# Two softmax attentions: queries biased, rotated and turned by halves, and output projections by head halves

## The chip, the cores and the metric

The kernel runs on one core of a Trainium2 chip. The time of a kernel is the device time of one launch in microseconds; the kernel before takes 1779.45 us, the median of three runs (1778.5 to 1780.82). Smaller is better.

## What is computed

Two transformer blocks of two layers each, 256 tokens by 1024 features, all in float32. In the order of the kernel the twelve stages are: ffn, sb (a stick-breaking attention), ffn, ffn, mla (multi-head latent attention), ffn, then mlstm, mlp, ple, swa (attention in a band of 128 keys, with a sink), mlp, ple. The change touches mla and swa. Cut to what matters here:

```python
def multi_head_latent_attention(h, positions, w_in, q_norm, w_uq, kv_norm, w_ukv, w_out):
    ...
        scores = jnp.where(mask, scores, -jnp.inf)
        p = jax.nn.softmax(scores, axis=-1).astype(v.dtype)
        return jnp.einsum('bhqk,bkhd->bqhd', p, v)
    ...
    return merge_blocks(o) @ w_out

def swa_sink_attention(x, pos, k_sh, v_sh, w_q, b_q, sinks, w_o, b_o):
    q = partial_rope((x @ w_q + b_q).reshape(B, S, A_Q_HEADS, A_HEAD_DIM), pos)
    ...
    m = jnp.maximum(jnp.max(scores, axis=-1), sink)
    e = jnp.exp(scores - m[..., None])
    probs = e / (jnp.sum(e, axis=-1) + jnp.exp(sink - m))[..., None]
    out = jnp.einsum('bnkgqs,bnskd->bnqkgd', probs.astype(x.dtype), vb).reshape(B, S, D_MODEL)
    return out @ w_o + b_o
```

Both have 16 heads. Behind mla comes x + rms_norm(m) and an ffn; behind swa a layer norm of ALPHA * x + mix and an mlp.

## The kernel before, in words

Every engine's program is written out by hand, with semaphores; nothing reorders it. Weights come in units of 1 MB (`STAGE_UNITS` says how many a stage has: 9 in mla, 10 in swa). A unit U+j of a stage is loaded by SP into one of two raw slots (`load`, L326), its high part is made by ScalarE (`split`, L1046: the wait is for the landing and for the unit four earlier to be done), its low part by VectorE (`split`, L1361), and TensorE then makes each product of three matmuls (L532 to L534: high by high, low by high, high by low). SP may load unit u only when the low part of unit u-2 has been made, since that frees the raw slot. The rows that a product turns round (`turned_high`, `turned_low`, 8 tiles of 128 features) are kept in the same two parts, from PSUM, by ScalarE and VectorE.

The head loop (`attention`, three functions of that name, one for each engine) goes over 16 heads. For a head TensorE makes scores (L786, L787), VectorE scales, masks and takes maxima (L1563 to L1571), ScalarE takes the exponential (L1237), TensorE turns the probabilities (L794), ScalarE copies them (L1230), and TensorE makes the values (L804 to L806) into `acc`, four banks that hold two 128-token tiles of 1024 features; `wk` is the other four banks. TensorE's order in step h is scores(h+2), turn_probs(h), values(h-1).

After the loop comes the output projection. `outputs(0)` (VectorE, behind head 11) divides the first 8 heads by their sums and `outputs(1)` the others, into `scratch_rows` (L1593). `turn_mixed` (TensorE, L544) turns all 16 tiles of it, `keep_mixed` keeps them (ScalarE L1080, VectorE L1388, four instructions each), and only then the 96 matmuls of the projection (units U+5 to U+8 in mla, U+6 to U+9 in swa, by column halves) start. Right behind `keep_mixed`, ScalarE and VectorE go on with `split_to(U + STAGE_UNITS[name] + 2)`: the last two units of the projection and the first two of the next stage. Only behind these four, in program order, stands what leaves the stage: `leave_rms` (L1057, L1425, L1428) after mla, `leave_norm` (L1762, L1766 and on) after swa, which must be through before TensorE can turn the new rows (L558, L560) and open the next stage.

At the entry of swa, the query rows of all 16 heads are made by two row products (`swa_stage`), biased by VectorE in two instructions of 1024 (L1743, L1744), rotated by GpSimd (first 128 tokens) and VectorE (the others, `rope`, L304 to L311), then turned by 32 transposes (L883) and copied out of PSUM by ScalarE (L1222) and VectorE (L1553) before the loop starts.

Of the kernel before, what the change touches and what calls it, by code (L numbers as in the profile page):

```python
# [91 lines left out]
def build(nc, a, out):  # L92
    ctx = ExitStack()
    with ctx:
# [220 lines left out]

        def diagonal(ap):
            return ap.rearrange("p (b n) -> p b n", n=P)[:, 0:3:2, :]
# [3 lines left out]
        def _(sp):  # L321
# [30 lines left out]

            def columns(U, w, col, n):
                w = col_units(w[:, col:col + n * GW])
                for j in range(n):
                    load(U + j, w[j], 8, GW)
# [10 lines left out]
            for s, (name, U, n) in enumerate(plan):  # L367
# [7 lines left out]
                if name == "mla":  # L375
# [7 lines left out]
                    quarters(U + 5, a["mla_w_out"][0])  # L383
# [7 lines left out]
                if name == "swa":  # L391
                    quarters(U, a["kv_w_2"], 0, 1)
                    quarters(U + 2, a["b_w_q_2"][0])
                    quarters(U + 6, a["b_w_o_2"][0])
# [15 lines left out]
        def _(pool):  # L410
# [65 lines left out]
            def swa_stage():  # L476
# [5 lines left out]
                pool.wait_ge(swa_s["rows_kept_v"], 2)  # L482
                rope(nc.gpsimd, order, swa_q[:, :, :, 0:ROPE2], sin2, cos2, ROPE2 // 2, 8192, [0]).then_inc(swa_s["roped"], 1)

            def vectors(upto):

                while sent[0] < min(upto, len(VECTORS)):
                    n = sent[0]
                    if n >= 3:
                        _, s, j = VECTORS[n - 3]  # L490
                        if STAGES[s] == "swa" and j < 2:
                            pool.wait_ge(*((swa_s["rows_kept_v"], 1), (swa_s["roped_v"], 1))[j])
# [32 lines left out]
        def _(pe):  # L525
# [12 lines left out]
            def turn_mixed(o):  # L538


                for t in range(T):
                    pe.wait_ge(mixed, T * o + t + 1)
# [5 lines left out]
                mix_fresh[0] = o  # L548

# [134 lines left out]

            def ffn(U, H, turn_second, between):
# [91 lines left out]
            def attention(sm, qT, kT, v):  # L777


                def scores(h):  # L780
                    s = wk[:, h % 2, :]
                    if h >= 2:
                        pe.wait_ge(sm["max_ready"], h - 1)
                    if sm is mla_s and h == MLA_COPIES[1][0]:
# [13 lines left out]
                def values(h):  # L798


                    pe.wait_ge(sm["probs_kept"], h + 1)
                    c = slice(h * HD, (h + 1) * HD)
# [7 lines left out]
                for h in range(HEADS):  # L810
# [3 lines left out]
                    if h:  # L814
                        values(h - 1)
                values(HEADS - 1)
# [7 lines left out]
            def mla_stage(U, turn_second):  # L824
# [49 lines left out]
                attention(mla_s, mla_qT, lambda h: mla_kT[:, h, :], lambda h, t: mla_v[:, t, h * HD:(h + 1) * HD])  # L874
# [77 lines left out]
            def swa_stage(U, turn_second):  # L952
# [5 lines left out]
                row_product(U + 4, lambda t, c: acc[:, t, BANK:D], halves=1)  # L958
                k = swa_kv[:, :, 0:KV_HEADS * HD].rearrange("p t (h w) -> p t h w", w=HD)
                pe.wait_ge(swa_s["roped"], 1)  # L960
                turn_heads(swa_s, 0, k, KV_HEADS, HD, 2)
                pe.wait_ge(swa_s["roped"], 2)
                pe.wait_ge(swa_s["roped_v"], 1)
                turn_heads(swa_s, 2, swa_q, HEADS, HD, 2)
                pe.wait_ge(swa_s["fill_a"], 5)
                pe.wait_ge(swa_s["fill_v"], 5)
                group = HEADS // KV_HEADS
                attention(swa_s, swa_qT, lambda h: swa_kT[:, h // group, :],
# [942 lines left out]
```

## Time and profile before

| what | value |
|---|---|
| median of 3 runs | 1779.45 us (1778.5 to 1780.82) |
| the profiled execution, its own time | 1777.46 us |
| its span | 1775.7 us |
| TensorE busy | 1680.2 us, 95% |
| VectorE busy | 961.9 us, 54% |
| ScalarE busy | 777.4 us, 44% |
| mean granted clock of TensorE | 0.958 of full |
| share of the chain that ended last | PE 82%, DVE 8%, DMA 4%, ACT 4% |

The span is what the trace covers; the execution's own time is 1.8 us longer. "PEclk" in a row is the granted clock of TensorE in that stretch: 1.00 is 2.4 GHz and 0.50 is 1.2 GHz. The chain follows the work that ended last back from step to step, so that an engine in it was what the end waited for at that moment. Times in the views count from the start of the span.

### The profile page before, as it was taken

What the parts mean: (1) busy time and instruction counts of PE and PEld (TensorE: products, weight loads), DVE (VectorE), ACT (ScalarE), POOL (GpSimd) and SP (SyncE); (2) the same over time, 40 slices, a digit from 0 to 9 for tenths busy, and PEclk for the clock granted to TensorE, in tenths of its full rate; (3) what the DMA queues carried; (4) which work ended last, traced back from release to release, by engine and by line L of the source; (5) the groups of instructions that cost most, each with busy time, mean ns of one, the idle gap of its engine ahead of it and who ended that gap; (6) DMA issues with size and microseconds to landing.
All of it is one profiled execution on the core that took longest, in us unless ns stands there. A gap on an engine that the chain in (4) does not pass through costs nothing.

```text
span 1775.7 us, 24258 instructions
## 1 busy us (share of the span) xinstructions
PE 1680.2 (95%) x10586; PEld 1518.0 (85%) x10586; DVE 961.9 (54%) x1022; ACT 777.4 (44%) x938; POOL 51.0 (3%) x120
## 2 busy tenths in 40 slices
PE   7999998999999999968999999898999889889998
PEld 7999897799999999857899988878998767789986
DVE  5544554454445544556654455565555664655556
ACT  5444534454435444536543444234444434344442
POOL 1000000100000000020000001000000010000000
PEclk9999998999999999989999998989999995799999
DMA  7655363046554655430465545345556440266652
GB/s 228 213 190 190 131 214 119 25 154 213 187 171 153 213 190 182 138 107 17 162 212 187 190 152 182 104 131 191 188 190 196 148 166 1 95 202 190 188 197 72
DMA packets 187720, 283.07 MB, mean 159 GB/s; under 512 B 5672, under 2 KB 142495, under 8 KB 187487
## 3 DMA queue, kind: packets, MB, share of 16 engines
q1 hardware_dynamic: 184702, 271.29, 46.3%
q0 software_dynamic: 2912, 10.24, 1.8%
q8 instruction: 83, 1.36, 0.3%
q14 instruction: 23, 0.18, 0.0%
HBM read 280.46 MB, written 1.05 MB: 159 GB/s over the span
## 4 chain that ended last, share of the span: by engine, by line
PE 82%; DVE 8%; DMA 4%; ACT 4%; issue 1%; POOL 1%; SPq 0%; DVEq 0%; ACTq 0%; POOLq 0%
PE wk L534 13%; PE wk L532 13%; PE wk L533 13%; PE acc L532 12%; PE acc L533 11%; PE acc L534 11%; DVE weights_low L1361 3%; ACT weights_high L1046 2%; PE wk L794 1%; PE wk L787 1%; DMA weights_raw<-ffn_w_in_dram 1%; DMA weights_raw<-mlp_w_up_dram 1%; DMA weights_raw<-mlp_w_down_dram 1%; PE wk L786 1%; PE wk L748 1%
## 5 line engine op out<-in xcount | busy, mean ns | idle before, releaser
L1361 DVE TENSOR_TENSOR weights_low<-weights_raw,weights_high 128x2048 fp32r<-128x2048 f32 x258 | 592.1, 2299 | 564.7 <-ACT weights_high L1046 564.7
L1046 ACT ACTIVATE weights_high<-weights_raw 128x2048 fp32r<-128x2048 f32 x258 | 492.7, 1912 | 263.3 <-PE acc L534 79.2
L532 PE MATMUL wk<-turned_high,weights_high 128*128 128x256 f32 x1936 | 548.2, 283 | 0.0
L534 PE MATMUL wk<-turned_high,weights_low 128*128 128x256 f32 x1936 | 547.8, 283 | 0.0
L533 PE MATMUL wk<-turned_low,weights_high 128*128 128x256 f32 x1936 | 547.8, 283 | 0.0
L532 PEld LDWEIGHTS wk<-turned_high,weights_high 128*128 128x128 f32 x1936 | 371.4, 192 | 3.1 <-issue 0.3
L533 PEld LDWEIGHTS wk<-turned_low,weights_high 128*128 128x128 f32 x1936 | 371.4, 192 | 2.5
L534 PEld LDWEIGHTS wk<-turned_high,weights_low 128*128 128x128 f32 x1936 | 371.4, 192 | 0.0
L532 PE MATMUL acc<-weights_high,hidden_high 128*128 128x512 f32 x616 | 243.0, 394 | 12.1 <-DVE hidden_low L1483 12.1
L533 PE MATMUL acc<-weights_low,hidden_high 128*128 128x512 f32 x616 | 242.0, 393 | 0.0
L534 PE MATMUL acc<-weights_high,hidden_low 128*128 128x512 f32 x616 | 241.2, 392 | 0.0
L532 PE MATMUL acc<-weights_high,turned_high 128*128 128x512 f32 (+2 forms) x556 | 203.3, 366 | 14.5 <-DVE turned_low L1379 5.5
L533 PE MATMUL acc<-weights_low,turned_high 128*128 128x512 f32 (+2 forms) x556 | 199.6, 359 | 0.0
L534 PE MATMUL acc<-weights_high,turned_low 128*128 128x512 f32 (+2 forms) x556 | 199.2, 358 | 0.0
L532 PEld LDWEIGHTS acc<-weights_high,hidden_high 128*128 128x128 f32 x616 | 117.0, 190 | 35.1 <-DVE hidden_low L1483 12.7
L1143 ACT ACTIVATE hidden_high<-hidden 128x512 fp32r<-128x512 f32 x68 | 43.0, 632 | 234.5 <-DVE hidden L1457 234.5
L534 PEld LDWEIGHTS acc<-weights_high,hidden_low 128*128 128x128 f32 x616 | 116.6, 189 | 25.0
L532 PEld LDWEIGHTS acc<-weights_high,turned_high 128*128 128x128 f32 x556 | 108.8, 196 | 34.2 <-issue 8.5
L533 PEld LDWEIGHTS acc<-weights_low,hidden_high 128*128 128x128 f32 x616 | 117.0, 190 | 21.8
L1140 ACT ACTIVATE hidden<-wk 128x512 f32<-128x512 f32 x68 | 40.6, 597 | 204.3 <-PE wk L534 204.2
L534 PEld LDWEIGHTS acc<-weights_high,turned_low 128*128 128x128 f32 x556 | 108.5, 195 | 14.5
L533 PEld LDWEIGHTS acc<-weights_low,turned_high 128*128 128x128 f32 x556 | 108.9, 196 | 13.5
(270 smaller groups left out, 1177.2 us busy)
## 6 DMA issues: line engine op xcount, KB each, us to landing
weights_raw<-ffn_w_in_dram SPq DMA_DIRECT2D x88, 1024.0 KB, 5.1
weights_raw<-ffn_w_out_dram SPq DMA_DIRECT2D x44, 1024.0 KB, 4.9
weights_raw<-mlp_w_up_dram SPq DMA_DIRECT2D x32, 1024.0 KB, 5.5
weights_raw<-mlp_w_down_dram SPq DMA_DIRECT2D x32, 1024.0 KB, 4.9
weights_raw<-sb_w_in_dram SPq DMA_DIRECT2D x12, 1024.0 KB, 5.1
weights_raw<-a_w_in_dram SPq DMA_DIRECT2D x12, 1024.0 KB, 5.1
weights_raw<-ple_w_gate_dram SPq DMA_DIRECT2D x8, 1024.0 KB, 5.0
weights_raw<-sb_w_out_dram SPq DMA_DIRECT2D x4, 1024.0 KB, 4.9
```

The lines of the kernel that those rows point to most:

```text
L532: nc.tensor.matmul(dst, lh, rh, start=first, stop=False)
L533: nc.tensor.matmul(dst, lh, rl, start=False, stop=False)
L534: return nc.tensor.matmul(dst, ll, rh, start=False, stop=last)
L748: nc.tensor.matmul(z[:, 0:S], neg_tri[:, :], sp[:, 0:S], start=False, stop=False, skip_group_check=True)
L786: nc.tensor.matmul(s[:, 0:P], qT[:, h, 0:P], kT(h)[:, 0:P], start=True, stop=True)
L787: nc.tensor.matmul(s[:, P:QB], qT[:, h, P:S], kT(h), start=True, stop=True).then_inc(sm["scores_ready"], 1)
L794: mm = nc.tensor.transpose(wk[:, 2 + h % 2, b * P:(b + 1) * P], hid[:, h % 3, b * P:(b + 1) * P], ident[:, :])
L1046: A(whi[:, u % RING, :], raw[:, u % RAW, :], ACT.Copy).then_inc(high_ready, 1)
L1140: A(hid[:, buffer, :], wk[:, bank, :], func).then_inc(act_ready, 1)
L1143: A(hTh[:, buffer].rearrange("p k s -> p (k s)"), hid[:, buffer, :], ACT.Copy).then_inc(hidden_high, 1)
L1361: V.tensor_tensor(wlo[:, u % RING, :], raw[:, u % RAW, :], whi[:, u % RING, :].bitcast(F32), ALU.subtract).then_inc(unit_ready, 1)
```

## The change

In both attentions the output projection is taken by halves of the heads. The first half of the mixed rows is turned inside the head loop, at h = 13 (`turn_half(name, 0)`, 8 transposes, into the part of `acc` whose values have been divided already), and kept behind head 14 on ScalarE and head 15 on VectorE. Then `out_product` makes unit 0 of the projection (first half of the heads, left columns), turns the second half (`turn_half(name, 1)`, 8 transposes), and goes on with the other three units. The weights of the projection are loaded by rows (`by_rows`) to match.

In swa the queries are biased, rotated and turned by halves too: the first 8 heads by VectorE before the loop, the last 8 rotated by GpSimd and turned inside the loop behind heads 4 and 5 (`turn_late`, two times 8 transposes), with one copy each by ScalarE and VectorE behind heads 5, 6 and 6, 7. The keys are turned between the two units of the second query product.

```diff
+            def by_rows(U, w):
+                w = quarter_units(w)
+                for h in range(2):
+                    for c in range(2):
+                        load(U + 2 * h + c, w[h, c], 4, BANK)
...
-                pool.wait_ge(swa_s["rows_kept_v"], 2)
-                rope(nc.gpsimd, order, swa_q[:, :, :, 0:ROPE2], sin2, cos2, ROPE2 // 2, 8192, [0]).then_inc(swa_s["roped"], 1)
+                pool.wait_ge(swa_s["rows_kept_v"], 3)
+                rope(nc.gpsimd, order, swa_q[:, :, 8:HEADS, 0:ROPE2], sin2, cos2, ROPE2 // 2, 8192).then_inc(swa_s["roped"], 1)
...
+            def turn_half(name, c):
+                for t in range(T):
+                    pe.wait_ge(mixed, MIXED_AT[name] + T * c + t + 1)
+                    for k in range(4 * c, 4 * c + 4):
+                        at = (k % 2) * S + t * P
+                        mm = nc.tensor.transpose(mix_bank(name, k // 2)[:, at:at + P], xn[:, t, k * P:(k + 1) * P],
+                                                 ident[:, :])
+                        if t == T - 1 and k % 2:
+                            mm.then_inc(mix_turned, 1)
...
+            def out_product(U, name, o):
+                mix_fresh[0] = o
+                for c in range(2):
+                    wait_unit(U + c)
+                    for t in range(T):
+                        mm = row_tile(U + c, acc[:, t, c * BANK:(c + 1) * BANK], 0, t, BANK)
+                    mm.then_inc(unit_done, 1)
+                    if c == 0:
+                        turn_half(name, 1)
+                for t in range(T):
+                    for c in range(2):
+                        if t == 0:
+                            wait_unit(U + 2 + c)
+                        mm = row_tile(U + 2 + c, acc[:, t, c * BANK:(c + 1) * BANK], 4, t, BANK)
...
+                def turn_late(i):
+                    if i == 0:
+                        pe.wait_ge(sm["roped"], 2)
+                    for b in range(2):
+                        if i:
+                            pe.wait_ge(sm["fill_v" if b else "fill_a"], 4)
+                        for e in range(2):
+                            for t in range(T):
+                                at = BANK + e * S + t * P
+                                mm = nc.tensor.transpose(acc[0:HD, b, at:at + P], swa_q[:, t, 8 + 4 * i + 2 * b + e, :],
+                                                         ident[:, :])
+                        mm.then_inc(sm["fill_ready"], 1)
...
                     if h:
                         values(h - 1)
+                    if late and h in (4, 5):
+                        turn_late(h - 4)
+                    if h == HEADS - 3:
+                        turn_half(name, 0)
...
+                    if h == HEADS - 2:
+                        keep_mixed(name, o, range(2))
...
             def swa_stage(U, outs, nv):
-                split_to(U + 7)
-                dve.wait_ge(unit_done, U + 6)
...
-                V.tensor_tensor(work[:, 0:D], acc[:, 0, :], vec[:, nv % 3, :], ALU.add).then_inc(swa_s["rows_kept_v"], 1)
-                chain.link(V.tensor_tensor(work[:, D:2 * D], acc[:, 1, :], vec[:, nv % 3, :], ALU.add))
...
+                keep_rows(0)
...
+                rope(V, chain, swa_q[:, :, 0:8, 0:ROPE2], sin2, cos2, ROPE2 // 2, 9216).then_inc(swa_s["roped_v"], 1)
+                split_to(U + 7)
+                keep_fills(swa_s, range(0, 2), 0, swa_kT, HD, 2)
+                keep_rows(1)
+                keep_fills(swa_s, range(2, 6), 0, swa_qT, HD, 2)
                 split_to(U + 8)
-                keep_fills(swa_s, range(0, 2), 0, swa_kT, HD, 2)
-                keep_fills(swa_s, range(2, 10), 0, swa_qT, HD, 2)
...
                 if name in ("mla", "mlstm", "swa"):
-                    keep_mixed(outs)
+                    keep_mixed(name, outs, range(0 if name == "mlstm" else 2, KD // 2))
```

How the order moves. First ScalarE at the exit of mla, from the last exponential to the table load of `leave_rms`; `turned_high` are the kept mixed rows, `weights_high` the splits of the last two projection units and of the first two units of the ffn. Before:

```order
L1237 ACTIVATE hidden,attention_stat<-hidden,attention_stat 128x256
L1230 ACTIVATE probs_turned<-wk 128x384 [waits mla_out_ready,mla_probs_turned]
L1237 ACTIVATE hidden,attention_stat<-hidden,attention_stat 128x128 [waits mla_max_ready]
L1237 ACTIVATE hidden,attention_stat<-hidden,attention_stat 128x256
L1230 ACTIVATE probs_turned<-wk 128x384 [waits mla_out_ready,mla_probs_turned] x2
L1080 ACTIVATE turned_high<-wk 128x512 [waits mixed_turned] x4
L1046 ACTIVATE weights_high<-weights_raw 128x2048 [waits unit_done,unit_landed_0]
L1046 ACTIVATE weights_high<-weights_raw 128x2048 [waits unit_done,unit_landed_1]
L1046 ACTIVATE weights_high<-weights_raw 128x2048 [waits unit_done,unit_landed_0]
L1046 ACTIVATE weights_high<-weights_raw 128x2048 [waits unit_done,unit_landed_1]
L1094 ACT_TABLE_LOAD
```

And now:

```order
L1307 ACTIVATE probs_turned<-wk 128x384 [waits mla_out_ready,mla_probs_turned]
L1156 ACTIVATE turned_high<-acc 128x512 [waits mixed_turned] x2
L1314 ACTIVATE hidden,attention_stat<-hidden,attention_stat 128x128 [waits mla_max_ready]
L1314 ACTIVATE hidden,attention_stat<-hidden,attention_stat 128x256
L1307 ACTIVATE probs_turned<-wk 128x384 [waits mla_out_ready,mla_probs_turned] x2
L1156 ACTIVATE turned_high<-wk 128x512 [waits mixed_turned] x2
L1122 ACTIVATE weights_high<-weights_raw 128x2048 [waits unit_done,unit_landed_0]
L1122 ACTIVATE weights_high<-weights_raw 128x2048 [waits unit_done,unit_landed_1]
L1122 ACTIVATE weights_high<-weights_raw 128x2048 [waits unit_done,unit_landed_0]
L1122 ACTIVATE weights_high<-weights_raw 128x2048 [waits unit_done,unit_landed_1]
L1171 ACT_TABLE_LOAD
```

Two of the four copies have moved ahead of the last head; the four splits still stand behind the other two, which now wait for the second half of the transposes. VectorE's order has changed in the same way (`turned_low` twice behind the last maxima, then the division, `turned_low` twice, and the four `weights_low`).

TensorE in the same loop as it is now, around h = 13 (L869 to L871 make the values of head 12, L569 is `turn_half`, L856 turns the probabilities of head 14):

```order
L869 MATMUL acc<-work,probs_turned 128x64 [waits mla_probs_kept]
L870 MATMUL acc<-work,probs_turned 128x64
L871 MATMUL acc<-work,probs_turned 128x64
L569 MATMUL acc<-identity,scratch_rows 128x128 [waits mixed]
L569 MATMUL acc<-identity,scratch_rows 128x128 x3
L569 MATMUL acc<-identity,scratch_rows 128x128 [waits mixed]
L569 MATMUL acc<-identity,scratch_rows 128x128 x3
L856 MATMUL wk<-identity,hidden 128x128 [waits mla_probs_kept,mla_probs_ready]
L856 MATMUL wk<-identity,hidden 128x128 x2
L869 MATMUL acc<-work,probs_turned 128x64 [waits mla_probs_kept]
```

Eight transposes stand inside the loop now, between head 12's values and head 14's probabilities; the other eight come behind the first 24 matmuls of the projection.

VectorE at the entry of swa, before:

```order
L1361 TENSOR_TENSOR weights_low<-weights_raw,weights_high 128x2048 [waits unit_high_ready] x2
L1743 TENSOR_TENSOR work<-acc,row_vectors 128x1024 [waits vec_loaded_1,unit_done]
L1744 TENSOR_TENSOR work<-acc,row_vectors 128x1024
L304 TENSOR_TENSOR work<-work,sines_cosines 128x128 [waits swa_roped,trig_ready,dve_chain]
L304 TENSOR_TENSOR work<-work,sines_cosines 128x128 x3
L309 TENSOR_TENSOR work<-work 128x16x8 [waits dve_chain]
L311 TENSOR_TENSOR work<-work 128x16x8
L1361 TENSOR_TENSOR weights_low<-weights_raw,weights_high 128x2048 [waits unit_high_ready]
L1553 COPY work<-wk 64x512 [waits swa_fill_ready] x5
L1753 TENSOR_SCALAR minus_sinks<-sinks 128x16 [waits sinks_loaded,bias_masks_ready]
L1563 SCALAR_TENSOR_TENSOR hidden<-wk,window_bias 128x384 [waits swa_scores_ready,dve_chain]
```

And now, from behind the rotation to the first maxima (L1836 adds the bias, L1445 is the split, L1637 the copies, L1647 the first head's scores):

```order
L1445 TENSOR_TENSOR weights_low<-weights_raw,weights_high 128x2048 [waits unit_high_ready]
L1637 COPY work<-wk 64x512 [waits swa_fill_ready]
L1836 TENSOR_TENSOR work<-acc,row_vectors 128x512 [waits unit_done]
L1836 TENSOR_TENSOR work<-acc,row_vectors 128x512
L1637 COPY work<-wk 64x512 [waits swa_fill_ready] x2
L1445 TENSOR_TENSOR weights_low<-weights_raw,weights_high 128x2048 [waits unit_high_ready]
L1854 TENSOR_SCALAR minus_sinks<-sinks 128x16 [waits sinks_loaded,bias_masks_ready]
L1647 SCALAR_TENSOR_TENSOR hidden<-wk,window_bias 128x384 [waits swa_scores_ready,dve_chain]
```

The first half's bias and rotation stand ahead of this piece. The split that stood between rotation and copies now stands between the last copy and the first head, and two of the copies are gone from here.

## Rows read from the trace of the kernel before

**Rows 1.** The page, chain that ended last, by engine.

```profile
PE 82%; DVE 8%; DMA 4%; ACT 4%; issue 1%; POOL 1%; SPq 0%; DVEq 0%; ACTq 0%; POOLq 0%
```

**Rows 2.** Chain of waits across the exit of the latent attention: start us, us, what.

```profile
836.33 1.32 PE wk L544 x10
...
838.64 1.10 ACT turned_high L1080 x2
839.74 1.81 ACT weights_high L1046
841.57 4.51 DVE weights_low L1361 x2
846.09 6.83 DMA weights_raw<-ffn_w_in_dram
852.94 1.92 ACT weights_high L1046
```

**Rows 3.** Timeline of PE, end of the latent head loop: start us, us, line, what [idle <-releaser].

```profile
833.24 0.55 PE L794 MATMUL wk<-identity,hidden 128*128 128x128 f32 x3 [0.42 <-ACT hidden L1237]
...
834.87 0.39 PE L806 MATMUL acc<-work,probs_turned 128*128 128x64 f32 x2
...
839.14 0.47 PE L532 MATMUL acc<-weights_high,turned_high 128*128 128x512 f32 x1 [0.85 <-DVE turned_low L1388]
...
862.12 2.05 PE L558 MATMUL wk<-rms_scales,x_rows 128*128 128x128 f32 x16 [0.96 <-DVE rms_scales L1402]
```

**Rows 4.** Busy time by stretch of that exit, of another exit, and of the banded head loop.

```profile
839.10:861.10 22.00, 21.96 (x96) 17.95 (x96) 13.34 (x10) 11.79 (x12) 0.00 (x0) 1.00 0.57 183
...
1207.00:1211.90 4.90, 0.31 (x3) 0.10 (x1) 3.52 (x4) 3.37 (x4) 0.00 (x0) 0.79 0.62 176
1211.90:1216.50 4.60, 4.51 (x11) 3.55 (x12) 2.08 (x3) 1.91 (x1) 0.00 (x0) 0.50 0.77 268
...
1462.40:1514.70 52.30, 52.30 (x196) 41.91 (x196) 21.67 (x63) 22.72 (x78) 0.00 (x0) 0.50 0.00 1
```

**Rows 5.** Timeline of DVE, entry of the banded attention.

```profile
1432.97 1.28 DVE L1737 TENSOR_TENSOR work<-acc,row_vectors 128x512 f32<-128x512 f32 x2
...
1452.63 2.28 DVE L1361 TENSOR_TENSOR weights_low<-weights_raw,weights_high 128x2048 fp32r<-128x2048 f32 x1
1454.83 2.08 DVE L1553 COPY work<-wk 64x512 f32<-64x512 f32 x3
...
1459.81 0.56 DVE L1563 SCALAR_TENSOR_TENSOR hidden<-wk,window_bias 128x384 f32<-128x384 f32 x1 [1.07 <-PE wk L787]
```

**Rows 6.** Timeline of PE, entry, one period of heads, and exit of the banded attention.

```profile
1447.94 1.03 PE L883 MATMUL wk<-identity,work 128*64 128x128 f32 x8
1452.86 5.08 PE L883 MATMUL wk<-identity,work 128*64 128x128 f32 x32 [3.88 <-DVE work L311]
...
1470.35 0.79 PE L786 MATMUL wk<-work 64*128 64x128 f32 x2
...
1473.93 0.79 PE L786 MATMUL wk<-work 64*128 64x128 f32 x2
...
1515.99 3.68 PE L544 MATMUL wk<-identity,scratch_rows 128*128 128x128 f32 x16 [1.28 <-DVE scratch_rows L1593]
1519.89 0.72 PE L532 MATMUL acc<-weights_high,turned_high 128*128 128x512 f32 x1 [0.23 <-DVE turned_low L1388]
```

**Rows 7.** Timeline of PE, one period of heads in the latent attention.

```profile
819.86 0.44 PE L786 MATMUL wk<-work 96*128 96x128 f32 x2
...
821.52 0.44 PE L786 MATMUL wk<-work 96*128 96x128 f32 x2
```

**Rows 8.** Chain of waits across the exit of the banded attention.

```profile
1520.48 1.81 ACT weights_high L1046
...
1526.84 7.56 DMA weights_raw<-mlp_w_up_dram
...
1546.78 1.97 PE wk L560 x8
```

More of the change, by code:

```diff
@@ L314, in rope, with mix_bank @@
             return last
+        MIXED_AT = {"mla": 0, "mlstm": 2 * T, "swa": 3 * T}
+        def mix_bank(name, b):
+            return wk[:, b, :] if name == "mlstm" else acc[:, b, 0:BANK] if b < 2 else wk[:, b - 2, :]
         def diagonal(ap):
@@ L783, in scores @@
                         pe.wait_ge(sm["max_ready"], h - 1)
+                    if late and h >= 8 and h % 2 == 0:
+                        pe.wait_ge(sm["fill_v" if h % 4 else "fill_a"], 4 + (h >= 12))
                     if sm is mla_s and h == MLA_COPIES[1][0]:
@@ L801, in values @@
                     pe.wait_ge(sm["probs_kept"], h + 1)
+                    if late and h == 8:
+                        pe.wait_ge(sm["fill_a"], 5)
+                        pe.wait_ge(sm["fill_v"], 5)
                     c = slice(h * HD, (h + 1) * HD)
@@ L1028, in _ @@
                     ple_stage(U, n, turn_second)
-                if name in ("mla", "mlstm", "swa"):
+                if name in ("mla", "swa"):
+                    out_product(U + STAGE_UNITS[name] - 4, name, outs)
+                    outs += 1
+                if name == "mlstm":
                     turn_mixed(outs)
@@ L1268, in mla_stage @@
                 keep_fills(mla_s, range(10, 18), 2, mla_qT, MLA_W)
-                attention(mla_s, False)
+                attention("mla", o, mla_s, False)
             def mlstm_stage(U):
@@ L1335, in _ @@
                 if name == "mla":
-                    mla_stage(U)
+                    mla_stage(U, outs)
                 if name == "mlp":
@@ L1604, in attention @@
                         outputs(0)
+                keep_mixed(name, o, range(2))
                 outputs(1)
@@ L1642, in mla_stage @@
                 dve.wait_ge(bias_ready, 3)
-                attention(mla_s, MLA_W ** -0.5, causal, False, outs)
+                attention("mla", outs, mla_s, MLA_W ** -0.5, causal, False)
             def mlstm_stage(U):
@@ L1891, in _ @@
                 if name in ("mla", "mlstm", "swa"):
-                    keep_mixed(outs)
+                    keep_mixed(name, outs, range(0 if name == "mlstm" else 2, KD // 2))
                     outs += 1
```

98 lines of the change are left out of this document (63 added, 35 removed).

## Prediction

> **What bounds the kernel now.** I read the page first: TensorE is 82% of the chain that ended last [rows 1], so nearly all of the time is dense products that the change doesn't touch. What it touches are two exits and one entry, so I read next the chain of waits across the exit of mla. The reader is to see that it runs through the splits and not through the 96 matmuls of the projection: the last copy, then ScalarE's split at 839.74, two low parts of VectorE (4.51 us), the landing of the second unit behind them (6.83 us), and a split again at 852.94 [rows 2], with the table load and `leave_rms` behind it. PE runs its projection beside that, busy 21.96 of 22.00 us [rows 4]. The timeline of PE shows what the change wants to fill: from the end of head 15's values (834.87 + 0.39 = 835.26) to the first dense matmul (839.14) there are 3.9 us, 2 of them transposes [rows 3]. Last comes the banded loop: PE is busy 52.30 of 52.30 us there, at a granted clock of 0.50, the lower level of 1.2 GHz [rows 4]; a head takes 1473.93 - 1470.35 = 3.58 us [rows 6], against 821.52 - 819.86 = 1.66 us in mla at 2.4 GHz [rows 7].
>
> **Exit of mla.** Removed: the 3.9 us between values and projection. Added in the loop: 8 transposes, which are half of the 16 that go out of the gap (16 tiles, 10 of them in 1.32 us, so 0.13 each, about 1.0 us [rows 2]), and on ScalarE two copies of 0.6 us ahead of head 15 (two in 1.10 us [rows 2]). The transposes at h = 13 lie beside ScalarE's work, but at the end of the loop PE already waits for ScalarE's exponentials (0.42 us at 833.24 [rows 3]), so the copies are on the path: from both bounds, 1.1 us (copies alone) to 2.1 us (transposes too), I take 1.4. The projection starts at 835.3 + 1.4 = 836.7 instead of 839.14. VectorE's two low copies come behind its last maxima and are hidden by the values of heads 14 and 15.
>
> The first 24 matmuls take a quarter of 22.00 us, 5.5 us [rows 4], to 842.2, and the first six transposes behind them 0.8 us. Only then can ScalarE keep the second half (1.1 us) and go on to the split that stood at 839.74: 842.2 + 0.8 + 0.1 + 1.1 = 844.1, **4.3 us later**. Everything on the chain behind it is the same and has the same length, the loads of the next stage included, since SP issues them when the low parts are made. So the ffn's rows are turned 4.3 us later than 862.12, although the projection itself ends at 836.7 + 22.0 + 1.0 = 859.7, 1.4 us earlier than 861.1. The bounds: 3.9 if the loop ends 0.4 earlier than I take, 4.7 if it ends later.
>
> That leaves PE idle from 859.7 to 862.12 + 4.3 = 866.4, 6.7 us, where it had 1.0. In this trace the clock stayed at 2.4 GHz through the gap of 1.0, and fell in one of 4.9 us (0.31 us busy, clock 0.79 in its mean), behind which 4.6 us of dense work ran at 0.50 [rows 4]. Half of such a stretch is lost: 2.3 us (0 if the second tile's norm hides it, 3.4 if it lasts longer). Sum for mla: 4.3 + 2.3 = **+6.6 us**. The Trainium skill, "TensorE: Matmul & The Clock Gate", section on oscillation, says that idle gaps of TensorE throttle its clock again, which speaks against this change; the 4.9 us gap agrees. Without a fall the sum for mla would be 4.3.
>
> **Entry of swa.** Before, PE waits 3.88 us for bias and rotation of the last query half, then turns 32 tiles, and VectorE starts the first head at 1459.81 [rows 5, 6]. Now the key transposes (1.03 us) stand between the two products, so the products end at 1448.9, and 16 transposes follow at once at 0.13, to 1451.0. VectorE adds the second half's bias (1.28 us for two [rows 5]) and makes two copies of 0.69 (2.08 for three [rows 5]), to 1451.9; ScalarE, behind its own copies, splits a unit (1.8 us, as in [rows 2]) to about 1452.9; VectorE's low part (2.28 us) ends at 1455.2, and the first maxima start at 1455.3: **-4.5 us**. It would be -6.8 without that split, which before lay in the wait for GpSimd and now is on the path. GpSimd's rotation of the last 8 heads ends by 1456, four heads before it is needed: nothing. Its cover is those four heads; without it PE would stand at head 4.
>
> **Loop of swa.** It is PE that bounds it, so what is put in is added: 16 transposes of `turn_late` and 8 of `turn_half` at the lower clock, 3.68/16 = 0.23 us each [rows 6], **+5.5**. The first heads, at 2.4 GHz until 1462.4 before (2.51 us busy [rows 4]), will start at the lower level, since PE stands still from 1452.5 to 1456.5, a gap like the 3.88 one; that costs between 0 and 2.5, I take **+1.0**. The copies of both engines are hidden: each is half idle in this loop (22.72 and 21.67 of 52.30 [rows 4]). The loop's 1459.81 to 1515.0 become 1455.3 to 1516.9, and the projection starts there instead of at 1519.89, 3.0 us earlier.
>
> **Exit of swa.** As in mla, but at the lower clock. Before, 16 transposes in 3.68 us [rows 6] stood ahead of the projection, and behind them it went on at 2.4 GHz. Now it follows the thin matmuls of the values directly. If the clock comes back only 4.6 us into it [rows 4], the first 24 matmuls take 5.5 + 2.3 = 7.8 us, to 1524.7; six transposes and the copies end at 1526.7, against 1520.48 for the split before [rows 8]: **+6.2**, handed down through the landing (7.56 us) to the turn at 1546.78 [rows 8]. If it already comes back in the 8 transposes at h = 13, three heads' remainders save 2.5 us and the dense start 2.3: **+1.4**. Nothing in the trace decides between them: 16 transposes in a row were enough, here are 8 with 3 more and values around them. I take +3.0, nearer the lower, as the place is most like that one. PE is idle some 7 us ahead of the mlp then, but the clock fell there before too, so that costs nothing new.
>
> **Sum.** 6.6 + 3.0 = +9.6 us. Against the profiled execution's own 1777.46 us (span 1775.7) that is 1787.1; the median of the runs lies 2.0 us higher, and so I say **1789 us**. A measurement of this kernel can tell about 0.2%, 3.6 us, from no change.
>
> **Rivals.**
> 1. The loop's clock comes back (faster). `turn_late` puts 8 full-height transposes behind heads 4 and 5. If they raise the clock to 2.4 GHz as the 16 of [rows 6] did, heads 6 to 15 take 1.66 us instead of 3.58, 10 x 1.92 = 19 us, and the exit costs 1.4 at most: 1789 - 19 - 1.6 = 1768. For it: mla's loop holds the higher level throughout. Against: 1.84 us of transposes lie between thin matmuls, and 52.30 us of unbroken busy time did not raise it. The Trainium skill ("TensorE: Matmul & The Clock Gate", "What's actually happening") says that activity releases the throttle; by that alone the loop would have been released long before, so the row contradicts it for matmuls this thin. It decides from the moment the clock rises behind head 5. Chance 0.10.
> 2. The splits don't matter (the change does what it is built for): the landings come sooner than 6.83 and 7.56 us behind the low parts, because ScalarE and VectorE ask later and evenly, and both stages gain what their projection gains, 1.4 and some 2: 1779.45 - 3.4 = 1776. Against: rows 2 and 8 have no slack in them. Chance 0.10, half of it inside 0.2%.
> 3. Only the order costs, the clock doesn't fall ahead of the ffn or the second tile hides it, and swa comes out even: +4.3, 1784. Chance 0.15.
> 4. Both clocks are unlucky: 4.7 + 3.4 + 6.2 = +14.3, 1794. Chance 0.15.
>
> My forecast has 0.45, and 0.05 is left for an even outcome of other kinds. Faster: 0.10 + 0.05 = 0.15. Same: 0.05 + 0.05, and 0.02 of rival 3, 0.12. Slower: the rest, 0.73. The range leaves out rival 1 and little else: from rival 2's 1776 to 1796, rival 4 with 2 us for the terms that I bounded loosely.
>
> **What would show it.** In the chain of the changed kernel's mla exit, the first split behind the copies 4 us later and the turn of the ffn's rows near 866.4; the projection starting near 836.7; a granted clock of 0.50 for the first dense work of that ffn. In swa the first maxima near 1455 + 6.6, the loop at 3.58 us a head and 0.50, its projection 3 us earlier, its split up to 6 us later. Wrong would be: splits at the old distance from the start of the mla stage; a loop at 1.66 us a head behind head 5; a landing that swallows the delay; or PE waiting for GpSimd at head 4.

## The result, and the profile after

The changed kernel takes 1785.76 us (median of 18 runs, 1782.61 to 1790.07) against 1779.48 us (18 runs, 1777.46 to 1783.87) of the kernel before on the same chip: ratio 1.0035, 95% interval 1.0028 to 1.0043, so 6.3 us slower. The forecast of 1789 us was on the right side and 3.2 us too high. The profiled execution's own time is 1785.22 us, its span 1783.5 against 1775.7.

The page, chain that ended last, by engine (answers to [rows 1]; no share moved by more than a point):

```profile
PE 83%; DVE 8%; DMA 4%; ACT 3%; issue 1%; POOL 1%; SPq 0%; DVEq 0%; ACTq 0%; POOLq 0%
```

Chain of waits across the exit of the latent attention, after (start us, us, what; answers to [rows 2]):

```profile
845.03 1.81 ACT weights_high L1122
846.86 4.50 DVE weights_low L1445 x2
851.38 5.92 DMA weights_raw<-ffn_w_in_dram
857.33 1.92 ACT weights_high L1122
```

Timeline of ScalarE at the same place, after:

```profile
836.29 0.49 ACT L1307 ACTIVATE probs_turned<-wk 128x384 f32<-128x384 f32 x1 [0.26 <-PE wk L856]
843.94 1.09 ACT L1156 ACTIVATE turned_high<-wk 128x512 fp32r<-128x512 f32 x2 [7.17 <-PE wk L569]
844.91 3.72 ACT L1122 ACTIVATE weights_high<-weights_raw 128x2048 fp32r<-128x2048 f32 x2
```

That is the cost in three lines: ScalarE has finished the last head at 836.8 and stands still for 7.17 us, waiting for transposes whose copies it must make, while the splits that everybody needs next are queued behind those copies.

Timeline of PE, one period of latent heads, end of the loop, and the turn of the ffn's rows, after (answers to [rows 7] and [rows 3]):

```profile
821.00 0.44 PE L848 MATMUL wk<-work 96*128 96x128 f32 x2
...
822.65 0.44 PE L848 MATMUL wk<-work 96*128 96x128 f32 x2
...
837.52 0.47 PE L545 MATMUL acc<-weights_high,turned_high 128*128 128x512 f32 x1
...
866.50 3.61 PE L582 MATMUL wk<-rms_scales,x_rows 128*128 128x128 f32 x16 [6.01 <-DVE rms_scales L1486]
869.86 0.36 PE L545 MATMUL acc<-weights_high,turned_high 128*128 128x256 f32 x1
```

The head that began at 821.52 before begins at 822.65: this execution is 1.1 us late ahead of anything that the change touches, and that is to be taken off what follows. (It is the same head: the copies of the probabilities, counted from the first head, are 1.1 us late too.) The projection does start sooner (837.52 against 839.14), and PE then waits 6.01 us where it waited 0.96.

Busy time by stretch, after (columns: PE, PEld, DVE, ACT, POOL, granted clock, DMA share, GB/s; answers to [rows 4]): the wait ahead of the ffn, the turn behind it, the banded loop, the first matmuls of its projection.

```profile
859.90:866.40 6.50, 0.59 (x3) 0.17 (x1) 4.66 (x6) 3.97 (x8) 0.00 (x0) 0.74 0.98 321
866.50:869.80 3.30, 3.30 (x15) 3.30 (x16) 2.43 (x6) 2.31 (x9) 0.00 (x0) 0.50 0.01 2
1464.00:1514.40 50.40, 50.40 (x189) 39.24 (x188) 22.40 (x64) 20.98 (x71) 0.00 (x0) 0.50 0.07 26
1519.90:1525.30 5.40, 5.40 (x25) 4.45 (x25) 1.71 (x4) 0.00 (x0) 0.00 (x0) 1.00 0.00 0
```

The clock fell to 1.2 GHz in the wait (a mean of 0.74 over 6.50 us is 3.4 us at the low level), was still there in the turn, and was at 2.4 GHz again for the projection of swa.

Entry of the banded attention, after, DVE's first maxima (answers to [rows 5]) and two timeline rows of PE (the ramp, that is the start of the loop before it is full, and one of the two groups of late transposes):

```profile
1460.39 0.56 DVE L1647 SCALAR_TENSOR_TENSOR hidden<-wk,window_bias 128x384 f32<-128x384 f32 x1
```

```profile
1461.91 0.79 PE L848 MATMUL wk<-work 64*128 64x128 f32 x2 [3.62 <-DVE attention_stat L1655]
...
1478.51 1.91 PE L836 MATMUL acc<-identity,work 128*64 128x128 f32 x8
```

Timeline of PE, the last two heads' values of the banded loop and the start of its projection, after:

```profile
1516.53 0.53 PE L869 MATMUL acc<-work,probs_turned 128*128 128x64 f32 x2
...
1518.37 0.33 PE L869 MATMUL acc<-work,probs_turned 128*128 128x64 f32 x2
...
1519.80 0.48 PE L545 MATMUL acc<-weights_high,turned_high 128*128 128x512 f32 x1
```

The same two matmuls take 0.53 us and then 0.33: the clock is back from about 1518.

Chain of waits across the exit of the banded attention, after (answers to [rows 8]):

```profile
1527.30 1.81 ACT weights_high L1122
...
1533.65 7.97 DMA weights_raw<-mlp_w_up_dram
...
1553.98 1.97 PE wk L584 x8
```

The turn of the mlp's rows is 7.2 us later than at 1546.78 [rows 8], 1.1 of it from ahead of the change.

### The profile page after: what moved, and what is told of

It reads as the page before. It is cut to its first block, busy times and chain, and to the rows that moved or that the text cites. A ratio compares the mean times of both kernels' runs of the same rounds, so it can differ in the third digit from the quotient of the medians.

```text
span 1783.5 us, 24278 instructions
## 1 busy us (share of the span) xinstructions
PE 1679.7 (94%) x10586; PEld 1518.1 (85%) x10586; DVE 962.4 (54%) x1030; ACT 777.6 (44%) x938; POOL 51.9 (3%) x126
## 4 chain that ended last, share of the span: by engine, by line
PE 83%; DVE 8%; DMA 4%; ACT 3%; issue 1%; POOL 1%; SPq 0%; DVEq 0%; ACTq 0%; POOLq 0%
PE wk L547 13%; PE wk L545 13%; PE wk L546 13%; PE acc L545 12%; PE acc L546 12%; PE acc L547 12%; DVE weights_low L1445 3%; ACT weights_high L1122 2%; PE wk L856 1%; PE wk L849 1%; DMA weights_raw<-ffn_w_in_dram 1%; DMA weights_raw<-mlp_w_up_dram 1%; DMA weights_raw<-mlp_w_down_dram 1%; PE wk L848 1%; PE wk L582 1%
## 5 line engine op out<-in xcount | busy, mean ns | idle before, releaser
L1445 DVE TENSOR_TENSOR weights_low<-weights_raw,weights_high 128x2048 fp32r<-128x2048 f32 x258 | 592.1, 2299 | 564.4 <-ACT weights_high L1122 564.4
```

Source lines behind the costliest of these rows:

```text
L1445: V.tensor_tensor(wlo[:, u % RING, :], raw[:, u % RAW, :], whi[:, u % RING, :].bitcast(F32), ALU.subtract).then_inc(unit_ready, 1)
```

## The experiments

Two questions. Which part of the change costs what? And is the cause the one that I gave, splits behind the second half's copies, or the rivals': additions in the loop, or the clock by itself? All runs stand against the kernel before on the same chip (medians of 1779.10, 1779.54 and 1778.13 us in the three sessions). Each median below is of 11 or 12 runs, but hoist's is of 6 and those of the four kernels with ramp32 in the name are of 4. Microseconds are differences of medians where nothing else is said; the ratio and its interval come from all runs, and where the two differ both are given.

| kernel | median us | ratio to before | 95% interval |
|---|---|---|---|
| mla_only | 1781.99 | 1.0019 | 1.0010 to 1.0027 |
| swa_only | 1780.22 | 1.0006 | 0.9998 to 1.0015 |
| swa_entry_only | 1778.76 | 0.9997 | 0.9988 to 1.0005 |
| hoist | 1769.89 | 0.9934 | 0.9907 to 0.9960 |
| hoist_mla | 1777.51 | 0.9988 | 0.9973 to 1.0003 |
| hoist_swa | 1776.15 | 0.9990 | 0.9982 to 0.9999 |
| before_hoist | 1784.52 | 1.0022 | 1.0010 to 1.0035 |
| fill_exit | 1773.06 | 0.9978 | 0.9961 to 0.9995 |
| ramp32_only | 1759.48 | 0.9888 | 0.9872 to 0.9903 |
| before_ramp32 | 1757.47 | 0.9883 | 0.9870 to 0.9896 |
| whole_entry_ramp32 | 1750.60 | 0.9843 | 0.9830 to 0.9856 |
| ramp32 | 1744.57 | 0.9805 | 0.9793 to 0.9818 |

**The parts alone.** mla_only leaves swa as it was:

```diff
-                    by_rows(U + 6, a["b_w_o_2"][0])
+                    quarters(U + 6, a["b_w_o_2"][0])
...
-                late = name == "swa"
+                late = False
...
+        HALVED = ('mla',)
...
-                if name in ("mla", "swa"):
+                if name in HALVED:
                     out_product(U + STAGE_UNITS[name] - 4, name, outs)
```

(and swa's other code as before the change).

> Only the latent attention's output projection goes by halves; the banded attention is entered and left as before the change. Theory (the two last weight splits of the stage stand behind the second half's copies, so the chain of the next weights is 4 to 5 us late, TensorE runs dry and its granted clock falls at the feed-forward's opening): the whole excess and more, +5 to +7 us over the kernel before, about 1785.5, with the feed-forward's rows turned near 866 us at 1.2 GHz. Rival 1 (it is the banded stage, its loop and its entry, that costs): within 1.5 us of the kernel before. Rival 2 (only the order costs, no clock fall): +2 to +4.5, with the granted clock whole behind the projection.

Measured 1781.99 us, +2.9 (by the ratio +3.4, interval 1.8 to 4.8). About half of the change's +6.3, and outside the 1.5 us of rival 1, which falls; but less than the 5 to 7 that I expected, between rival 2's bounds, although the clock did fall as in the change (the turn of the ffn's rows took 3.63 us here, 3.61 in the change).

swa_only is the mirror of it (`quarters` for mla's weights, its projection whole):

> The banded attention's entry by halves and its output projection by head halves; the latent attention is left as before the change. Theory: entry -4 us, loop +5, exit +1 to +5: between 0 and +5 over the kernel before, most likely +3, about 1782.5. Rival 1 (the banded stage carries all of the excess): +6. Rival 2 (the banded stage gains by itself and the latent exit alone costs): -2 or better.

Measured 1780.22, +1.1, in the range given and within what can be told from no change.

swa_entry_only keeps both projections whole:

> Only the bias, rotation and turn by halves at the banded attention's entry; both output projections are whole, as before the change. Theory: the first maxima come some 4.5 us sooner, the late transposes at 1.2 GHz give 3.5 to 4 of them back in the loop: -1 to 0 against the kernel before, not to be told from no change. Rival 1 (the late transposes lie beside VectorE's waits and cost nothing): -4.5. Rival 2 (the maxima gain is absorbed by the loop's clock, and the transposes come on top): +3 or more.

Measured 1778.76, -0.3: the theory's value. The gain at the first maxima is all returned inside the loop. So the parts are +3.4, -0.5 (entry) and +1.6 (exit of swa, swa_only less swa_entry_only by the ratios), +4.5 in all against 6.3 together; with intervals of 1.5 us for each that difference isn't a finding. The profiled executions, one of each, add up: span over span, each less its own lateness in the latent heads (0.66, 0.09, 1.70 and 1.1 us), mla_only is +4.0, swa_only +2.8, swa_entry_only +0.1 and the change +6.6.

**The cause.** If the queue order is what costs, it can be mended without undoing the change:

```diff
                 keep_probs(HEADS - 1)
+                split_to(upto)
...
                 outputs(1)
+                split_to(upto)
```

The first is ScalarE's, behind the last head's probabilities; the second VectorE's, behind the last division; `upto` counts the last two projection units in. The splits come out of the later call.

> The changed kernel, with the splits of the last two projection units put ahead of the second half's copies on ScalarE and VectorE, in both softmax attentions; nothing else. Theory: the next stage's chain starts before 840 us again instead of 845, TensorE does not run dry, the granted clock stays whole at the feed-forward's opening, and what the overlapped projections save comes out: 6 to 12 us faster than the change, 1774 to 1780, so at or below the kernel before. Rival 1 (the order of the splits is not what costs): within 1.5 us of the change, 1784 to 1787. Rival 2 (the splits are now in the way of the second half's copies, which TensorE waits for): the projection starts 1 to 3 us later and the gain is under 4 us.

Measured 1769.89 us, ratio 0.9934: 9.2 us faster than the kernel before and 15.5 than the change (+6.3, taken against each one's own kernel before, as in all that follows), more than expected (by the ratio 11.7 us faster than the kernel before, interval 7.1 to 16.5; one of the six runs is far below the others, 1754.50). Timelines of the hoisted kernel, ScalarE and PE:

```profile
835.36 0.49 ACT L1307 ACTIVATE probs_turned<-wk 128x384 f32<-128x384 f32 x1 [0.26 <-PE wk L856]
835.75 3.71 ACT L1122 ACTIVATE weights_high<-weights_raw 128x2048 fp32r<-128x2048 f32 x2
843.02 1.09 ACT L1156 ACTIVATE turned_high<-wk 128x512 fp32r<-128x512 f32 x2 [3.57 <-PE wk L569]
```

```profile
860.12 2.05 PE L582 MATMUL wk<-rms_scales,x_rows 128*128 128x128 f32 x16 [0.54 <-DVE rms_scales L1487]
```

The splits now lie in what was the 7.17 us wait, the copies are still in time, and the ffn's rows are turned at 860.12 instead of 866.50, at the high clock, 0.54 us after the projection. The same in the banded exit, chain of waits of the hoisted kernel: the two low parts begin at 1513.21, straight behind the division, where in the change they began at 1529.13.

```profile
1511.92 1.29 DVE scratch_rows L1678 x2
1513.21 4.41 DVE weights_low L1446 x2
1517.64 7.59 DMA weights_raw<-mlp_w_up_dram
```

By exit (the new call under `if name == "mla"` or `"swa"`):

> The changed kernel with the splits moved ahead of the second half's copies in the latent attention alone. Theory (each exit carries its own late chain, some 4 to 5 us of it, and TensorE's clock falls behind it): about half of the hoisted kernel's 16 us, 6 to 9 us faster than the change, 1777 to 1780, with 2.4 GHz at the feed-forward's opening. Rival (all 16 come from one exit): 1785 or 1770.

> The changed kernel with the splits moved ahead of the second half's copies in the banded attention alone. Theory: 7 to 10 us faster than the change, 1776 to 1779; this split follows 16 heads at 1.2 GHz, so it is moved ahead of more (the transposes of the second half, their copies and the wait between). The feed-forward still opens at 866 us at the low clock. Rival (all 16 come from one exit): 1785 or 1770.

Measured 1777.51 and 1776.15 us, 0.6 and 2.0 less than the kernel before (by the ratios 2.1 and 1.8), so 6.9 and 8.3 less than the change: together 15.2, and the hoisted kernel has 15.5. Both exits carried the same debt, and neither rival stands.

Is the move good by itself? The same two lines in the kernel before:

> The kernel before, with the same two-line move as in the hoisted run (the splits of the last two projection units straight behind the loop's last work on ScalarE and VectorE, ahead of the copies of the mixed outputs). A control. Theory (the move repairs what the halves broke, since before the change those splits already came before TensorE's last transposes were done): within 2 us of the kernel before. Rival (the move is good whatever the projection does, so the 16 us of the hoisted kernel are not the change's debt): 8 us or more faster than the kernel before, 1771 or less.

Measured 1784.52 us, 5.0 us slower than the kernel before, by the ratio 3.9 (interval 1.8 to 6.2). The rival falls, and my "within 2 us" is missed on the other side. Timelines of PE and VectorE and the clock of that kernel at the exit of mla, and its clock at the opening of the mlp:

```profile
842.17 0.76 PE L546 MATMUL acc<-weights_high,turned_high 128*128 128x512 f32 x1 [3.72 <-DVE turned_low L1469]
```

```profile
836.94 4.48 DVE L1442 TENSOR_TENSOR weights_low<-weights_raw,weights_high 128x2048 fp32r<-128x2048 f32 x2
```

```profile
842.00:845.00 3.00, 2.83 (x7) 2.28 (x8) 1.82 (x4) 0.00 (x0) 0.00 (x0) 0.50 1.07 359
...
1550.00:1556.00 6.00, 5.54 (x47) 5.33 (x45) 5.68 (x11) 2.92 (x6) 0.00 (x0) 1.00 0.00 0
```

With the projection whole, VectorE's 4.48 us of splits stand ahead of low copies that PE needs now: the projection starts at 842.17 instead of 839.14, behind 3.72 us of idleness, and at 1.2 GHz. With halves, the first half's copies have been made inside the loop, and the splits have 24 matmuls to hide behind. So the two edits need each other: halves alone +6.3, the move alone +5, both together -9.2 us. The profiled execution, 1777.87 us, is one of the three quickest of its twelve (1777.50 to 1778.68; the other nine lie from 1783.08 to 1788.04). It does lose at the exit of mla: the ffn's rows are turned at 866.08, 3.8 us late beyond its 0.2 us in the latent heads. But it gets nearly all of that back around the exit of swa, where its clock stays at 1.00 into the mlp (1550 to 1556); in the kernel before it was at 0.50 there. The nine others have the lower mean clocks (0.953 to 0.958, against 0.960 to 0.963), which fits a missing gain of this kind, but none of them was profiled.

**The clock at the ffn's opening.**

```diff
                     out_product(U + STAGE_UNITS[name] - 4, name, outs)
+                    if name == "mla":
+                        for j in range(48):
+                            nc.tensor.transpose(wk[:, 3, P * (j % 4):P * (j % 4 + 1)], ident[:, :], ident[:, :])
```

> The changed kernel with 48 transposes of the identity, whose results nobody reads, on TensorE between the latent attention's output projection and the turn of the feed-forward's rows, so that its idle stretch at 860 to 866 us is filled; nothing is moved. It prices the clock's fall by itself. Theory: the feed-forward's rows are still turned near 866 us, but at 2.4 GHz, and 2 to 3.5 us come back: about 1783. Rival (the fall costs nothing, since the delayed chain holds the opening whatever the clock): within 1 us of the change, 1785 to 1786.5. Rival 2 (the fillers end too late and push the turn): 1788.

Measured 1773.06 us, 12.7 less than the change, which no theory gave. Its twelve times fall into two groups: nine from 1770.7 to 1773.8 and three from 1783.3 to 1785.4. The profiled execution (1772.72) is of the first. Timeline of PE in it:

```profile
861.02 5.40 PE L1106 MATMUL wk<-identity 128*128 128x128 f32 x48
867.28 2.05 PE L582 MATMUL wk<-rms_scales,x_rows 128*128 128x128 f32 x16 [0.87 <-DVE rms_scales L1489]
869.90 0.36 PE L545 MATMUL acc<-weights_high,turned_high 128*128 128x256 f32 x1 [0.57 <-DVE turned_low L1466]
...
1486.21 1.91 PE L836 MATMUL acc<-identity,work 128*64 128x128 f32 x8
1488.06 0.51 PE L848 MATMUL wk<-work 64*128 64x128 f32 x2
```

At the ffn the fillers did what they were put in for, and it was worth little: the turn takes 2.05 us instead of 3.61, and the first dense matmul comes at 869.90, against 869.86 in the change, whose execution was 0.7 us ahead of this one in the latent heads (821.00 against 821.66 for the same head). So that fall costs 0.7 us in these two traces. The 11 us come from 600 us later: behind the second late group of transposes the banded loop's clock is back.

```profile
1464.20:1488.00 23.80, 23.68 (x88) 17.94 (x88) 10.43 (x30) 11.01 (x37) 0.44 (x1) 0.50 0.22 85
1488.00:1505.00 17.00, 17.00 (x119) 13.82 (x119) 13.48 (x39) 11.73 (x43) 0.00 (x0) 1.00 0.00 1
```

That is my rival 1 to the letter, in a kernel that has nothing new in that loop. In the change the same instructions at 1478.51 and 1483.81 didn't bring the clock back. So what the loop runs at can go either way, with nothing that the traces show between them but a small shift in time. The other three times weren't profiled, but every run has its mean granted clock on record: 0.957 in each of the three, 0.962 to 0.968 in the nine (0.967 in the profiled one), 0.953 to 0.961 in the change. So they are executions without the return, by their clock. They lie 0.3 to 2.5 us below the change's median, which fits the 0.7 us but is too few runs to size it.

**The loop's clock.** In the change the loop is at the low clock from its start, behind a wait of 3.62 us. In the kernel before it is not: its first scores still run at 1.00, with two waits under 1 us ahead of and among them (timeline of PE, before), PE is busy 2.51 of 4.40 us, and the clock falls at 1462.4 [rows 4].

```profile
1458.81 0.46 PE L786 MATMUL wk<-work 64*128 64x128 f32 x2 [0.87 <-DVE work L1553]
...
1461.34 0.48 PE L786 MATMUL wk<-work 64*128 64x128 f32 x2 [0.98 <-DVE attention_stat L1571]
```

So the next experiment puts 32 transposes behind the first two heads' scores, and nothing else:

```diff
                 scores(0)
                 scores(1)
+                if name == "swa":
+                    filler(32)
...
+                def filler(n):
+                    for j in range(n):
+                        nc.tensor.transpose(acc[:, 1, BANK + P * (j % 4):BANK + P * (j % 4 + 1)], ident[:, :], ident[:, :])
```

> The hoisted kernel with 32 transposes of the identity, whose results nobody reads, behind the first two heads' scores of the banded loop, where TensorE waits 3.6 us for the maxima. Theory (the granted clock falls because of that gap, and the loop's thin matmuls then never raise it again, while at 2.4 GHz a head would take about 1.8 instead of 3.58 us): the loop's 58 us at 1.2 GHz go, and it ends 20 to 30 us sooner: 1740 to 1750. Rival 1 (the loop's matmuls cannot hold the clock either, and it falls some heads later): under 8 us gained, over 1762. Rival 2 (ScalarE and VectorE, each busy 22 us of the loop's 52, bind as soon as TensorE is faster): the loop falls to about 2.5 us a head, 1752 to 1756.

> The changed kernel with the same 32 transposes in the banded loop's ramp and no move of the splits. Theory: the loop's clock and the splits' place are two separate debts, so the gain over the change is that of the ramp alone, 20 to 30 us, 1756 to 1766, and 12 to 17 us are left between it and the kernel with both. Rival (with the loop faster, the next stage's weights or VectorE's splits bind the exit): under 12 us gained, over 1774.

> The kernel before (queries prepared whole, projections whole, no move of the splits) with the same 32 transposes in the banded loop's ramp. It tells whether the loop's clock is a debt of the kernel before, and what the halves with moved splits are worth once it is paid. Theory (it was there before the change): 20 to 30 us faster than the kernel before, 1750 to 1759, so that the halves with moved splits are worth about 10 us beside it, as they are without it. Rival (the clock could be kept only because the changed kernel turns half the queries ahead of the loop): under 5 us gained, over 1774.

Measured 1744.57 us on the hoisted kernel (25.8 less than it), 1759.48 on the change (26.3 less) and 1757.47 on the kernel before (20.7 less than its 1778.13). All three lie inside the theory's ranges, so the low loop was a debt of the kernel before already. Timeline of PE and busy time of the best kernel:

```profile
1452.70 3.71 PE L842 MATMUL acc<-identity 128*128 128x128 f32 x32
...
1461.90 0.48 PE L852 MATMUL wk<-work 64*128 64x128 f32 x2
...
1463.84 0.49 PE L852 MATMUL wk<-work 64*128 64x128 f32 x2
...
1465.69 1.04 PE L836 MATMUL acc<-identity,work 128*64 128x128 f32 x8
```

```profile
1458.80:1485.00 26.20, 26.20 (x183) 21.09 (x183) 20.63 (x60) 19.66 (x69) 0.00 (x0) 1.00 0.11 44
```

A head takes 1.94 us instead of 3.58, PE still without a gap, and the granted clock is 1.00 throughout. ScalarE and VectorE, busy 19.66 and 20.63 of 26.20 us, don't bind yet, so both rivals fall. What isn't separated is why the filler works: it fills PE's idle time, and it also puts 32 full-height transposes ahead of the thin matmuls. In the kernel before it keeps the clock although no single long wait stood in its place; no run filled that place with thin matmuls instead.

What is the halved entry worth at that clock?

> The best kernel so far (splits moved, 32 transposes in the ramp, both projections by halves), but with the banded attention's queries biased, rotated and turned whole, as before the change. It prices the halved entry once the loop runs at 2.4 GHz. Theory (the late transposes then cost 1.04 us of TensorE for eight instead of 1.91, and the maxima's 4.5 us are kept): 2 to 4 us slower than that kernel's 1744.6, 1747 to 1749. Rival (its worth is nothing, as at 1.2 GHz): within 1 us.

Measured 1750.60, 6.0 us over the best kernel as it stands and 7.4 against each one's kernel before: more than expected, and far from the rival's nothing. The first scores come at 1451.22 in the best kernel and at 1458.47 here, though the best kernel's execution was 1.4 us the later one in the latent heads; each late group costs 1.0 us. Part of it is the clock again: with queries turned whole, PE waits 3.88 us first and turns most of the 32 tiles at 1.2 GHz:

```profile
1450.00:1456.80 6.80, 5.78 (x27) 4.53 (x28) 5.18 (x8) 1.77 (x3) 1.60 (x4) 0.50 0.61 205
```

**A version that beats both** is thus ramp32, the change with moved splits and a filled ramp: 1744.57 us, 0.9805 of the kernel before, 35 us faster than it and 41 than the change. Against before_ramp32, which has the filled ramp alone, the change and the move are worth 14.3 us, more than the about 10 that I expected.

## Why the prediction was right, and where it wasn't

*The chain across mla's exit, +4.3: held.* Less the 1.1 us that this execution was late already, the projection starts at 836.4 (forecast 836.7) and the split is at 843.9 (844.1; the forecast's own terms add up to 844.2). At the turn of the ffn's rows it is +3.3 instead of +4.3, because the landing took 5.92 us instead of 6.83; mla_only has 5.89 there. I had carried the old length over as a constant. That hoist gains what it does shows the cause, not only the sum.

*The clock behind it, +2.3: mis-sized.* That it falls was right, the 0.50 is in the trace. I charged half of a 4.6 us stretch as dense work. But the stretch at the low clock lies on the wait's end and on transposes between which copies are waited for anyway: the turn took 1.6 us more, and 0.7 us of it came through, by fill_exit. Of the 6.8 us at the low level 3.4 lay in the wait, where PE had nothing to do. Exit of mla: 3.3 + 0.7 = +4.0 in place of +6.6; mla_only says +4.0 by its trace and +3.4 by its ratio. This is the main error of the forecast.

*Entry of swa, -4.5: held.* First maxima at 1460.39; less the 5.1 us (1.1 + 4.0) that the trace is late by then, 1455.3, which is the forecast's number, and by the forecast's path: the bias, the two copies, the split's low part (2.29 us, ended at 1460.1), then the maxima. GpSimd's rotation cost nothing: PE waits for it nowhere.

*Loop of swa, +5.5 and +1.0: held.* Three groups of eight at 1.71 us (chain of waits) are 5.1. swa_entry_only, where entry gain, two groups and low first heads should come to +0.2 by my terms, measured -0.5 by its ratio and +0.1 by its trace.

*Exit of swa, from +1.4 to +6.2, took +3.0: near the lower bound.* The split is at 1527.30 - 5.1 = 1522.2, +1.7, since the clock came back behind `turn_half` at h = 13, in the last head's values and before the projection. So the projection starts at 1519.80 - 5.1 = 1514.7, 2.2 us sooner than the forecast's 1516.9. The longer landing (7.97 against 7.56) adds 0.4: +2.1 at the turn. For a value between the bounds I had nothing but a likeness of the place, so that +3.0 came out near what was measured is in part luck. And one term that I put at nothing wasn't: the clock fell ahead of the mlp before too, but now it stays at 0.50 until 5 us behind the start of the turn (1553.98 to about 1559), where it was 4.4 (1546.78 to about 1551), and the stage is some 0.5 us later for it.

*The sum:* 4.0 + 2.1 and some 0.5 behind the turn are 6.6, with the 1.1 from ahead of it the 7.8 us between the spans. The medians say 6.3.

*The rivals.* 2 fell (a landing swallowed 0.9 us of 4.3, not all). 3 was nearest in size, 1784, but by the wrong mechanism, since the clock did fall. 4 didn't come. 1 didn't come in the change, but my argument against it was too strong: I took 52.30 us of busy time at 0.50 as a reason against a release of this loop. fill_exit shows it released behind the second `turn_late`, and ramp32 shows the same thin matmuls holding 2.4 GHz for the whole loop. The reading that fits these traces is that the loop, a few microseconds in, stays at the level that it has by then (1.00 in the kernels with the filler, 0.50 in the others), and that late transposes may or may not lift it. The Trainium skill ("TensorE: Matmul & The Clock Gate") is right in its section on oscillation, that idle gaps throttle: the trace agrees here with its 3.62 us, and filling that gap was the largest gain in this study. The kernel before had only waits under 1 us there, so a gap of that length doesn't explain its low loop; what took its clock down at 1462.4 isn't shown. What I missed is that the profile before showed the low loop itself as plainly as the change's cost.

## What to carry to other kernels

When work is moved off a serial stretch, look at what is queued behind it on the helper engines: in an in-order queue a copy that now waits for a later result holds up every split behind it, and the moved work and the order of that queue have to be changed together (halves alone +6.3 us, order alone +5, both together -9). Before counting what a long busy stretch does, look at its granted clock and at the idle time ahead of it; a few microseconds of filler there were worth more (21 to 26 us) than the whole rearrangement (14).

## What the runs showed of the hardware

- A loop of thin matmuls, PE 100% busy, stayed at 1.2 GHz for 50 us and, entered at the higher level, stayed at 2.4 GHz for 26.20 us and more. Its busy share doesn't tell which.
- Which level it gets can differ between executions of one kernel: fill_exit's times lie in two groups some 11 us apart, with mean granted clocks of 0.962 to 0.968 and 0.957. hoist and hoist_mla each had one execution 12 us or more below the next (1754.50 and 1762.12), with mean granted clocks of 0.971 and 0.968 where their others have 0.954 to 0.962; the same cause fits, but no trace shows where.
- A fall of the clock isn't worth half of its length where a part of it lies in a wait: 6.8 us at the ffn's opening (3.4 of them idle) cost 0.7, while the banded loop's cost 21 to 26.
- The same kernel prefix, up to the latent heads, was up to 2.7 us later from one profiled execution to the next (1.1 in the change, 2.7 in ramp32), so a few tenths of a per cent are to be read from medians, and places in a trace only against an anchor ahead of the change.
